# Row blocks turned by transposing DMAs in place of TensorE transposes, in a hybrid decoder layer

## What was changed

For every tile but the first, the eight TensorE transposes of a row block and ScalarE's copy to `hT` are gone. SP's queue issues one transposing DMA for each block (`turn`), from `hb` straight into `hT`, ahead of the load that takes the same place in the queue's order. Its completion sets `u_block` free, and also `h_scale` of the block after next, which writes the same `hb`. The first turn of a tile waits for the last gate chunk of the tile before, which reads `hT`. The GLU's part j now stands in front of `u_block(j)`, for j from 0 to 5, on all four engines. The first tile and the memory blocks are turned as before.

```diff
--- before.py
+++ after.py
@@ -238,8 +238,10 @@
         fr_ms = sig("front_ms", fronts)
         fr_r = sig("front_rstd", fronts)
         fr_h = sig("front_h", fronts)
-        fr_t = sig("front_transposed", fronts)
-        hT_cp = sig("hT_copied", [(n, j) for n in tn for j in range(8)])
+        fr_t = sig("front_transposed", [f for f in fronts if f[0] == "m" or f[1] == 0])
+        hT_cp = sig("hT_copied", [(0, j) for j in range(8)])
+        hT_dma = [sig(f"hT_turned{k}", [(n, j) for n in tn[1:] for j in range(8) if fpos["x", n, j] % 2 == k], 16)
+                  for k in range(2)]
         memT_cp = sig("memT_copied", [(b, j) for b in range(NB) for j in range(2)])
         kvmm = sig("kv_matmul", [(b, k) for b in range(NB) for k in range(2)])
         kT_cp = sig("kT_copied", range(NB))
@@ -310,6 +312,14 @@
                 src = rows(x_d, n, j) if kind == "x" else mem_d[n, j * 128:(j + 1) * 128, :]
                 e.dma_start(out=xn[q % 3].v(), in_=src).then_inc(x_ld[q % 3].sem, 16)
 
+            def turn(n, j):
+                k = fpos["x", n, j] % 2
+                e.wait_ge(fr_h.sem, fr_h.at("x", n, j))
+                if j == 0:
+                    e.wait_ge(gmm.sem, gmm.at(n - 1, 7))
+                e.dma_start(out=hT.v([[1024, 8], [1, 128]], off=j * 128), in_=hb[k].v([[128, 8], [1, 128]]),
+                            transpose=True).then_inc(hT_dma[k].sem, 16)
+
             def store(n, j):
                 k = (8 * n + j) % 3
                 e.wait_ge(x_add[k].sem, x_add[k].at(n, j))
@@ -332,8 +342,11 @@
                 load_front(f)
             for n in range(1, N):
                 q0 = fpos["x", n, 0] if tiles[n][1] else fpos["m", tiles[n][0], 0]
-                for f in fronts[q0 + 3:fpos["x", n, 7] + 1]:
-                    load_front(f)
+                for q in range(q0 + 3, fpos["x", n, 7] + 4):
+                    if fronts[q - 3][0] == "x":
+                        turn(n, fronts[q - 3][2])
+                    if q <= fpos["x", n, 7]:
+                        load_front(fronts[q])
                 for j in range(8):
                     store(n - 1, j)
                 if n + 1 < N:
@@ -591,9 +604,8 @@
                     square(("x", n, 2))
                     kT_copy(b)
                 for j in range(8):
-                    hT_copy(n, j)
-                    if 1 <= j <= 6:
-                        glu_tanh(n - 1, j - 1)
+                    if j < 6:
+                        glu_tanh(n - 1, j)
                     if j + 3 < 8:
                         square(("x", n, j + 3))
                 q_copy(n, 0)
@@ -687,7 +699,11 @@
                 q = fpos[front]
                 e.wait_ge(fr_r.sem, fr_r.at(*front))
                 if q >= 2:
-                    e.wait_ge(fr_t.sem, fr_t.at(*fronts[q - 2]))
+                    kind, n, j = fronts[q - 2]
+                    if kind == "x" and n > 0:
+                        e.wait_ge(hT_dma[q % 2].sem, hT_dma[q % 2].at(n, j))
+                    else:
+                        e.wait_ge(fr_t.sem, fr_t.at(*fronts[q - 2]))
                 e.tensor_scalar(out=hb[q % 2].v(), in0=xn[q % 3].v(), scalar1=st_in.v([[1, 1]], off=4 * (q % 3) + 2),
                                 scalar2=None, op0=ALU.mult).then_inc(fr_h.sem, 1)
 
@@ -995,11 +1011,9 @@
                 for j in range(8):
                     if j + 2 < 8:
                         h_scale(("x", n, j + 2))
-                    if j >= 1:
-                        u_copy(n, j - 1)
-                        if j <= 6:
-                            glu_mult(n - 1, j - 1)
-                u_copy(n, 7)
+                    if j < 6:
+                        glu_mult(n - 1, j)
+                    u_copy(n, j)
                 carry_in(n, 0)
                 rotate_in(n, 0)
                 out_norm(n - 1, 0)
@@ -1196,8 +1210,8 @@
                 for j in range(8):
                     if j + 3 < 8:
                         front_rstd(("x", n, j + 3))
-                    if 1 <= j <= 6:
-                        ssm_gate(n - 1, j - 1)
+                    if j < 6:
+                        ssm_gate(n - 1, j)
                 for j in range(8):
                     out_row(n - 1, j)
                     residual(n - 1, j)
@@ -1229,17 +1243,17 @@
                         e.wait_ge(ug_cp.sem, ug_cp.at(0, 2))
                     else:
                         e.wait_ge(yg_cp.sem, yg_cp.at(n * NT - 1, 2))
-                elif n > 0 and tiles[n][1] == 0:
-                    e.wait_ge(memT_cp.sem, memT_cp.at(tiles[n][0], j))
-                elif n > 0:
-                    e.wait_ge(yg_cp.sem, yg_cp.at(n - 1, 1 + j))
                 for dc in range(8):
                     ins = e.transpose(tr[j % 2].v([[1, 128]], off=dc * 128), hb[q % 2].v([[1, 128]], off=dc * 128),
                                       identb.v())
                 ins.then_inc(fr_t.sem, 1)
 
             def u_block(n, j):
-                e.wait_ge(hT_cp.sem, hT_cp.at(n, j))
+                if n == 0:
+                    e.wait_ge(hT_cp.sem, hT_cp.at(n, j))
+                else:
+                    k = fpos["x", n, j] % 2
+                    e.wait_ge(hT_dma[k].sem, hT_dma[k].at(n, j))
                 if j >= 2:
                     e.wait_ge(um_cp.sem, um_cp.at(n, j - 2))
                 elif n > 0:
@@ -1272,7 +1286,6 @@
 
             def q_chunk(n, a):
                 if a == 0:
-                    e.wait_ge(hT_cp.sem, hT_cp.at(n, 7))
                     if n > 0:
                         e.wait_ge(gate.sem, gate.at(n - 1, 7))
                 else:
@@ -1284,10 +1297,13 @@
             def u_transpose(n, c):
                 if c == 0:
                     e.wait_ge(um_cp.sem, um_cp.at(n, 7))
-                    e.wait_ge(hT_cp.sem, hT_cp.at(n, 6))
-                elif c == 1:
-                    e.wait_ge(hT_cp.sem, hT_cp.at(n, 7))
-                else:
+                    if n == 0:
+                        e.wait_ge(hT_cp.sem, hT_cp.at(n, 7))
+                    elif tiles[n][1] == 0:
+                        e.wait_ge(memT_cp.sem, memT_cp.at(tiles[n][0], 1))
+                    else:
+                        e.wait_ge(yg_cp.sem, yg_cp.at(n - 1, 2))
+                elif c == 2:
                     e.wait_ge(ug_cp.sem, ug_cp.at(n, 0))
                 for k in range(8):
                     ins = e.transpose(tr[c % 2].v([[1, 128]], off=k * 128),
@@ -1595,12 +1611,9 @@
                     memory_transposes(tiles[n][0])
                     memory_kv(tiles[n][0])
                 for j in range(8):
-                    transposes(("x", n, j))
-                    if j >= 1:
-                        u_block(n, j - 1)
-                        if j <= 6:
-                            glu(n - 1, j - 1)
-                u_block(n, 7)
+                    if j < 6:
+                        glu(n - 1, j)
+                    u_block(n, j)
                 q_chunk(n, 0)
                 u_transpose(n, 0)
                 u_transpose(n, 1)
```

## The computation

```python
def reference(x, mem, g_pre, w_in, ...):
    h = rmsnorm(x, g_pre[i])
    proj = h @ w_in[i]                       # 1024 -> 2048
    val, gate = proj[..., :MIX_W], proj[..., MIX_W:]
    u_pool = val[..., :384]
    u_ssm = val[..., 384:768]
    q = val[..., 768:]
    y_pool = pool_mixer(u_pool, ...)         # causal window means minus identity, per-group map
    y_ssm = s5_mixer(u_ssm, ...)             # diagonal state-space scan, then the GLU below
    y_att = memory_attention(q, mem, ...)    # 4 heads into 256 memory tokens
    y = jnp.concatenate([y_pool, y_ssm, y_att], axis=-1) * jax.nn.silu(gate)
    out = y @ w_out[i]
    x = x + rmsnorm(out, g_post[i])

# at the end of s5_mixer
    y = jax.nn.gelu(y.reshape(bsz, l, SSM_W))
    z = y @ w_glu
    out = z[..., :SSM_W] * jax.nn.sigmoid(z[..., SSM_W:])
```

## Baseline

| | before |
|---|---|
| time, median of 3 (lowest to highest) | 1273.88 us (1264.1 to 1279.39) |
| profiled execution: time; span of its slowest core | 1262.54 us; 1261.0 us |
| TensorE matmul busy | 1001.9 us (79%) |
| VectorE busy | 791.4 us (63%) |
| ScalarE busy | 634.2 us (50%) |
| GpSimd busy | 409.2 us (32%) |
| mean granted TensorE clock, by core | 0.917 to 0.943 |
| the chain that ended last | TensorE 36%, VectorE 30%, issue 14%, ScalarE 9%, GpSimd 6%, DMA 4% |
| SP's and ScalarE's DMA queue (q1) | 72.65 MB, 16.7% of the 16 engines' span |

### Its profile

How to read it: one execution, slowest core, us unless ns; L and a number is a source line. 1 busy time by engine, 2 the same in 40 slices (tenths; PEclk the granted TensorE clock), 3 DMA queues, 4 the chain that set the end, 5 groups by cost and what they waited for, 6 DMA issues and landing times.

```text
span 1261.0 us, 18387 instructions; the slowest of 8 cores (1256.9 to 1261.0 us)
## 1 busy us (share of the span) xinstructions
PE 1001.9 (79%) x6056; PEld 499.3 (40%) x6056; DVE 791.4 (63%) x995; ACT 634.2 (50%) x850; POOL 409.2 (32%) x535
## 2 busy tenths in 40 slices
PE   2366859797989879878889788987898889979772
PEld 2344414443454334533454244433453344424331
DVE  4566539656855678467954786467855596477521
ACT  4433368564365545555565536553655437543421
POOL 3730104413252216322542226221632235221331
PEclk9568779898999999999999999998999899998997
DMA  7452500226330570147031642066123722162037
GB/s 216 145 134 68 86 0 1 84 51 161 107 101 18 136 182 30 56 90 192 37 117 27 158 135 81 4 153 165 34 85 79 164 76 84 37 162 70 0 81 187
DMA packets 34909, 119.52 MB, mean 95 GB/s; under 512 B 4160, under 2 KB 5888, under 8 KB 34816
## 3 DMA queue, kind: packets, MB, share of 16 engines
q0 software_dynamic: 11952, 37.30, 17.9%
q1 hardware_dynamic: 20560, 72.65, 16.7%
q10 hardware_dynamic: 2304, 8.39, 2.2%
HBM read 88.50 MB, written 33.55 MB: 97 GB/s over the span
## 4 chain that ended last, share of the span: by engine, by line
PE 36%; DVE 30%; issue 14%; ACT 9%; POOL 6%; DMA 4%; DVEq 1%; SPq 0%; POOLq 0%; ACTq 0%
PE ps_all L1269 13%; DVE late L762 5%; PE ps_all L1263 5%; PE ps_all L1438 4%; PE ps_all L1248 4%; DVE late L761 4%; DVE SA L795 3%; DVE yaT L784 3%; DVE late L795 3%; DVE late L764 2%; DVE late L774 2%; POOL late L1096 2%; PE ps_all L1237 2%; PE ps_all L1392 1%; ACT hb L427 1%
## 5 line engine op out<-in xcount | busy, mean ns | idle before, releaser
L1269 PE MATMUL ps_all<-hT,wi 128*128 128x512 bf16 x1664 | 389.9, 392 | 1.7 <-ACT wi L359 1.6
L1438 PE MATMUL ps_all<-late,Gt 128*128 128x512 bf16 x1024 | 247.2, 389 | 22.4 <-DVE late L774 18.9
L1269 PEld LDWEIGHTS ps_all<-hT,wi 128*128 128x128 bf16 x1664 | 162.7, 101 | 199.3 <-issue 27.8
L1438 PEld LDWEIGHTS ps_all<-late,Gt 128*128 128x128 bf16 x1024 | 95.8, 99 | 151.5 <-issue 52.1
L774 DVE SCALAR_TENSOR_TENSOR late<-ps_all,st_out,gpost 128x1024 f32<-128x1024 f32 x64 | 82.1, 1283 | 115.1 <-POOL st_out L1061 101.0
L691 DVE TENSOR_SCALAR hb<-xn,st_in 128x1024 bf16<-128x1024 f32 x72 | 75.0, 1041 | 83.5 <-POOL st_in L1046 71.8
L1067 POOL DMA_DIRECT2D late<-x x64 | 57.1, 893 | 171.1 <-DVE late L774 161.6
L1079 POOL TENSOR_TENSOR Gt<-yaT,PT 128x1024 bf16<-128x1024 bf16 x16 | 40.2, 2512 | 212.7 <-ACT PT L466 212.7
L1248 PE MATMUL ps_all<-wi,hT 128*128 128x384 bf16 x512 | 96.3, 334 | 11.6 <-ACT hT L378 7.4
L795 DVE TENSOR_TENSOR_SCAN SA<-Up 96x1040 f32<-96x1040 bf16 (+1 forms) x32 | 76.4, 2388 | 35.7 <-ACT Up L455 35.2
L409 ACT ACTIVATE PT<-ps_all 128x1024 bf16<-128x1024 f32 x64 | 65.3, 1020 | 60.9 <-PE ps_all L1375 60.8
(11 more groups left out here) (133 smaller groups left out, 1570.2 us busy)
## 6 DMA issues: line engine op xcount, KB each, us to landing
xn<-x SPq DMA_DIRECT2D x64, 512.0 KB, 4.2
late<-x POOLq DMA_DIRECT2D x64, 512.0 KB, 5.8
out<-late SPq DMA_DIRECT2D x64, 512.0 KB, 3.1
Gt<-w_in ACTq DMA_DIRECT2D x16, 512.0 KB, 4.6
xn<-mem SPq DMA_DIRECT2D x8, 512.0 KB, 5.6
late<-w_out POOLq DMA_DIRECT2D x8, 256.0 KB, 9.7
wkv<-w_kv POOLq DMA_DIRECT2D x8, 128.0 KB, 5.7
wg<-w_glu POOLq DMA_DIRECT2D x3, 192.0 KB, 3.6
```

Of the source, the lines that this page charges most:

```text
L1269: ins = e.matmul(bank.v([[1, 512]], off=512 * h), lhsT=wi.v([[1, 128]], off=dc * 2048 + col), rhs=hT.v([[1, 512]], off=dc * 1024 + 512 * h ...
L1438: ins = e.matmul(bank.v([[1, 512]], off=512 * h), lhsT=Gt.v([[1, 128]], off=c * 1024 + j * 128), rhs=wo.v([[1, 512]], off=c * 1024 + 512 * ...
```

## Measured

The kernel now needs 0.79% more time.

| | before | after |
|---|---|---|
| time, median of 19 runs each | 1275.53 us | 1282.24 us |
| ratio, 95% interval | | 1.0079 [1.0053, 1.0105] |
| profiled execution, span of its slowest core | 1261.0 us | 1284.8 us |
| spans of the eight cores | 1256.9 to 1261.0 us | 1264.0 to 1284.8 us |
| TensorE matmul busy | 1001.9 us | 979.4 us |

The kernel became 0.8% slower. Run a second time, beside the experiments, the changed kernel stood at 1.0108 [1.0079, 1.0137]. The ratio is that of the fast runs alone, while the medians also hold the slow ones, three before and two after. ScalarE's busy time fell by 50.1 us. TensorE's fell by 22.5 us, less than the 34 us of transposes that went, at a mean granted clock of 0.909 instead of 0.921 on these cores. The time rose all the same.

The account below looks back on a forecast made before the run. TensorE was taken to bound the row blocks; uncovered starts and longer block pairs were to add 17 us (5 us turns) to 40 us (6 us turns), in the middle 1274 + 28 = 1302 us, range 1248 to 1385.

Parts of the forecast that it names:

- the sign: Whole kernel: slower by over 1% at chance 0.60, within 1% at 0.13, faster by over 1% at 0.27.
- The sum, 1274 + 28 us: Whole kernel: the middle of 17 us longer (5 us turns) and 40 us longer (6 us turns), giving 1302 us.
- 4 us or less: Faster case: turns landing this soon hide in the two-buffer ring, starts cost some 2 us a tile, kernel about 1257 us.
- the first turn is not covered: Tile start: the turn waits for the last gate chunk, only one 1.46 us GLU part covers it; 3.5 us.
- a turn takes 5 to 6 us and lengthens every pair of blocks: Row blocks: block j+2 is scaled only after turn j lands; at 5 us a pair takes 6.7 us against 6.4.
- The predicted 2.5 to 6 us for each of seven tiles: Row-block stage: some 2.5 us longer a tile with 5 us turns, some 6 us longer with 6 us turns.
- a pair of blocks took 6.4 us before, with TensorE as the bound: Row blocks before: TensorE fills about 3.2 us a block with hardly a gap, 0.61 us of it transposes.
- at best 25 us gained: Row blocks: removing transposes gains about 3.5 us a tile at best, 25 us in all, to 1249 us.
- The order of the GLU: Row blocks: a GLU part's tanh (0.60) and product (0.67) now precede the next, keeping such blocks near 3.0 us.

## Afterwards

### Why the prediction was right about the sign and wrong about the size

**What made the kernel slower.** The latency of the transposing DMA lies open at the first and at the last row block of a tile, and taking the transposes off TensorE bought nothing between them. With blocks 0 and 7 turned by TensorE again, two loads issued ahead of the first turn, and the other six blocks still turned by DMA, the kernel went from 1.0108 [1.0079, 1.0137] to 0.9946 [0.9931, 0.9961] of the time before. The row blocks of the seven tiles, from a tile's last gate chunk to the next tile's first query chunk, took 210.4 us before and 223.3 with the change. Putting block 7 back took 10.9 us off this; putting block 0 back and issuing the loads early, done in one run and not told apart, took off another 12.6; what remains, 199.8 us, is 10.6 below before. That rest is not a gain of the turns between the ends: there the blocks follow each other every 3.35 us, and every 3.29 us with the new order and TensorE's transposes alone. The traffic of the turns as such isn't the cause: with 49 of the 56 turns left the time was 1.0021 [0.9994, 1.0048].

**The sign was right by luck.** The sum, 1274 + 28 us, came from an open start of 3.5 us a tile and from turns of 5 to 6 us that lengthen every pair of blocks. The turns landed in 3.5 us, and for 4 us or less the prediction had a figure on the faster side, 1257 us. So the oversized turn put the sum on the right side, and a gain that didn't come and a tail that wasn't foreseen put the kernel there.

**That the first turn is not covered (right).** I put 3.5 us at each tile's start. TensorE stood for 2.10 us there. But the wait has a second half that I didn't see: SP's queue issues in order, the turn waits for the last gate chunk, and the loads of blocks 3 and 4 stand behind it. In the kernel before they had been issued long ahead. ScalarE's waits for loads went from 10.7 to 40.5 us, and the blocks were 3.3 us behind by the third one.

**That a turn takes 5 to 6 us and lengthens every pair of blocks (wrong, the term that was mis-sized).** It landed in 3.5 us at the median, for 256 KB. Only four scales, at the heads of tiles, waited for a turn. The Trainium skill (Advanced Engine Details and Errata, X-Bar Transpose (TRN2)) says that transposing DMAs are as fast as regular ones. In the time that they hold the DMA engines the trace differs: in the changed kernel a turn's packets of 256 bytes took 24 ns each, 5.9 us per MB over the 16 engines, and the packets of 4 KB in the same queue 196 ns, 3.0 us per MB. The predicted 2.5 to 6 us for each of seven tiles came out as about 3.6 for three of them, 2.1 for the first, and -0.5 to 1.5 for those that begin a sequence; there the projection did not wait for the first turn, behind the memory blocks.

**That a pair of blocks took 6.4 us before, with TensorE as the bound (wrong, and with it the gain).** The prediction set at best 25 us gained against the costs. It read one block of 3.2 us, 655.32 to 658.52, whose rows stand nearly without a gap. But two blocks took 7.17 us. Just ahead of the block that it read and again inside the next one TensorE waited for VectorE's GLU product:

```profile
654.02 1.46 PE L1263 MATMUL ps_all<-Ug,wg 128*128 128x512 bf16 x6 [0.81 <-DVE late L703]
...
661.19 1.46 PE L1263 MATMUL ps_all<-Ug,wg 128*128 128x512 bf16 x6 [0.76 <-DVE late L703]
```

With the turns alone, in the old order, two blocks took 7.16 us, and TensorE's waits for that product went from 20.0 to 41.8 us. What sets the pace is a loop through four engines that lasts two blocks. In the changed kernel, timeline of tile 5:

```profile
806.38 0.60 ACT L400 ACTIVATE late<-ps_all 128x512 f32<-128x512 f32 x1 [1.53 <-PE ps_all L1277]
806.87 1.05 ACT L386 ACTIVATE yaT<-xn 128x1024 bf16<-128x1024 f32 x1
...
808.51 0.55 POOL L1060 TENSOR_TENSOR st_in<-st_in,small 128x1 f32<-128x1 f32 x1
...
809.23 1.50 DVE L707 TENSOR_SCALAR hb<-xn,st_in 128x1024 bf16<-128x1024 f32 x1 [0.60 <-POOL st_in L1060]
...
810.69 0.69 DVE L719 SCALAR_TENSOR_TENSOR late<-late,ps_all 128x512 f32<-128x512 f32 x1
...
811.52 1.46 PE L1277 MATMUL ps_all<-Ug,wg 128*128 128x512 bf16 x6 [0.46 <-DVE late L719]
...
813.13 0.60 ACT L400 ACTIVATE late<-ps_all 128x512 f32<-128x512 f32 x1 [1.58 <-PE ps_all L1277]
```

Tanh, square of a later block, its root, its scale, and only then, in VectorE's order, the GLU product that lets the next GLU part go: 6.75 us from tanh to tanh two blocks on. TensorE's 0.61 us isn't in this loop. The new order shortened two blocks from 7.17 to about 6.7 us with the turns, and to 6.6 us with TensorE's transposes. It also moved the last GLU part from in front of block 6 to in front of block 5; so the blocks were only 0.4 us behind at block 6, and block 7's turn, which no GLU part covers in this order, left them 2.7 us behind. In the old order with turns alone, block 7 was covered (1.3 us behind block 6) and nothing was caught up: 1.0121 [1.0084, 1.0158].

**The sums.** A pair of 6.7 us against 6.4 and 3.5 us at the start make 4.7 us a tile and not 2.5; the prediction does not say what it took off. Against the 7.17 us that two blocks took, a pair of 6.7 us would have been no loss at all. The gain of 25 us less 2 us at the start of seven tiles makes 1263 us and not 1257.

**The tail (not seen).** The prediction spoke of the first turn and the pairs, not of the last one. TensorE stood 2.83 us for it. The two waits were each followed by over 3 us at a granted clock of 0.50 (1.2 GHz); before, TensorE kept 1.00 at both places.

**The order of the GLU.** The new order with TensorE's transposes cost 0.48% [0.22%, 0.73%] by itself, which I had taken for free: the first projection of a tile that begins a sequence stood behind a GLU part that waits for V (10.9 instead of 8.6 us in tile 4), and ScalarE's copies of blocks 6 and 7 lay open. Under the turns the order made no difference that can be measured in the time.

**Open.** The changed kernel's cores lie 20.8 us apart (1264.0 to 1284.8), those of before 4.1. This spread is outside the row blocks and goes with the granted clock. Between the row blocks of one tile and the next, six spans a core, the changed kernel took 637.5 to 657.7 us, with 44.9 us at 0.50 on the core with the shortest of these sums and 84.8 us on the one with the longest; before it was 643.6 to 647.6 us with 61.4 to 71.7 us at 0.50. What makes the clock fall there, and whether the turns have a part in it, no run isolates.

### What to carry to other kernels

A DMA in place of an engine's work costs its latency at each place where the pipeline starts or drains, even where the steady state hides it; count these places, try turning the first and the last block the old way, and look at what else stands behind the new wait in the same in-order queue. A block in which an engine has no gap doesn't make it the bound: read as many blocks as there are buffers in the ring, here two, follow one buffer round its loop, and see whether the instruction to be removed lies on it. When a variant is faster than before, compare it also with the kernel that has everything but the new instruction.

### What the runs showed of the hardware that I had not expected

- A scale of 128x1024 from fp32 to bf16 on VectorE took 0.75 us, or 1.50 us where it started within GpSimd's multiplication of 1.16 us: all 28 long ones of 72 on one core before overlapped it, and none of the short ones did. The Trainium skill (SBUF — State Buffer, Who interferes with whom) says that such VectorE operations and GpSimd hold a shared port pair in turn; the trace agrees. This 0.75 us lies in the loop above.
- TensorE's granted clock fell to 0.50 behind idle times of only 2.10 and 2.83 us, and stayed 1.00 where the kernel before had its transposes in that place.
- A turn of 256 KB took 3.0 to 5.9 us, 3.5 at the median, and kept SP 1.24 us for its issue against 0.53 for a load; behind two loads in the same queue it took 6.2 us.
- Per byte a turn held the DMA engines twice as long as the plain transfers of its queue: 24 ns for 256 bytes against 196 ns for 4 KB.
